# Who rounds off the tokens, and a first refill in two halves, at the heads of three expert stages

**Profile.** How to read it: one execution, slowest core, us unless ns; L and a number is a source line. 1 busy time by engine, 2 the same in 40 slices (tenths; PEclk the granted TensorE clock), 3 DMA queues, 4 the chain that set the end, 5 groups by cost and what they waited for, 6 DMA issues and landing times.

```text
span 1771.3 us, 18844 instructions
## 1 busy us (share of the span) xinstructions
PE 1696.1 (96%) x8222; PEld 857.3 (48%) x8222; DVE 326.0 (18%) x770; ACT 285.6 (16%) x535; POOL 64.7 (4%) x92
## 2 busy tenths in 40 slices
PE   8999999989998999999998989999999999899996
PEld 7764443333433776543333333356544454565653
DVE  1340000000000325100000000031224132322222
ACT  2301110101010222110010101123240110122212
POOL 4000000000000101000000000040000000100000
PEclk9999999999999999999999999999999999899999
DMA  9878999999999936899999999995343426389996
GB/s 329 298 285 359 430 426 427 428 427 427 427 427 417 355 131 250 352 427 428 427 428 428 426 428 427 421 335 198 142 142 131 154 95 251 129 340 425 424 425 264
DMA packets 84498, 597.32 MB, mean 337 GB/s; under 512 B 5720, under 2 KB 14672, under 8 KB 51376
## 3 DMA queue, kind: packets, MB, share of 16 engines
q1 hardware_dynamic: 80848, 586.28, 81.5%
q0 software_dynamic: 3552, 9.65, 1.7%
HBM read 594.86 MB, written 1.05 MB: 336 GB/s over the span
## 4 chain that ended last, share of the span: by engine, by line
PE 66%; issue 18%; DMA 13%; DVE 1%; ACT 1%; POOL 0%; SPq 0%; POOLq 0%; DVEq 0%
PE psum L713 29%; PE psum L507 15%; DMA ring<-in_w_gate_dram 10%; PE psum L539 8%; DMA ring<-in_w_up_dram 3%; PE psum L701 3%; PE psum L746 2%; PE psum L546 2%; PE psum L566 1%; PE psum L662 1%; PE psum L579 1%; PE psum L594 1%; PE psum L767 1%; PE psum L499 1%; PE psum L606 0%
## 5 line engine op out<-in xcount | busy, mean ns | idle before, releaser
L713 PE MATMUL psum<-ring,xT 128*64 128x512 f32 (+1 forms) x2048 | 424.2, 562 | 35.6 <-DMA ring<-in_w_up_dram 18.8
L713 PEld LDWEIGHTS psum<-ring,xT 128*64 128x64 f32 x2048 | 147.0, 137 | 285.4 <-issue 248.9
L507 PE MATMUL psum<-ring,xT 128*128 128x512 f32 x592 | 258.5, 593 | 2.2 <-DVE work L2060 1.5
L713 PE MATMUL psum<-ring,work 128*64 128x512 f32 x1056 | 234.9, 593 | 2.9 <-ACT work L1355 1.4
L507 PEld LDWEIGHTS psum<-ring,xT 128*128 128x128 f32 x592 | 111.1, 190 | 136.9 <-issue 133.5
L1910 DVE TENSOR_TENSOR work<-work,psum 128x512 f32<-128x512 f32 (+1 forms) x48 | 43.5, 907 | 639.0 <-PE psum L713 639.0
L713 PEld LDWEIGHTS psum<-ring,work 128*64 128x64 f32 x1056 | 75.2, 137 | 147.6 <-issue 138.6
L539 PE MATMUL psum<-xT,ring 128*128 128x256 f32 x512 | 113.3, 380 | 1.5 <-DVE xT L1594 1.5
L1355 ACT COPY work<-psum 128x512 f32<-128x512 f32 (+1 forms) x48 | 24.7, 515 | 525.2 <-PE psum L767 525.2
L539 PEld LDWEIGHTS psum<-xT,ring 128*128 128x128 f32 x512 | 96.1, 190 | 15.0 <-DVE xT L1594 1.9
L1252 ACT ACTIVATE work<-psum 128x512 f32<-128x512 f32 (+1 forms) x86 | 49.5, 589 | 226.2 <-PE psum L507 119.0
(11 more groups left out here) (275 smaller groups left out, 1273.1 us busy)
## 6 DMA issues: line engine op xcount, KB each, us to landing
ring<-in_w_gate_dram SPq DMA_DIRECT2D x53, 2048.0 KB, 22.3
ring<-in_w_up_dram SPq DMA_DIRECT2D x53, 2048.0 KB, 24.4
ring<-in_w_down_dram SPq DMA_DIRECT2D x52, 2048.0 KB, 23.8
ring<-in_w_in_dram SPq DMA_DIRECT2D x16, 2048.0 KB, 9.7
ring<-in_w_exp_up_dram SPq DMA_DIRECT2D x16, 2048.0 KB, 20.6
ring<-in_w_exp_down_dram SPq DMA_DIRECT2D x11, 2048.0 KB, 22.3
work<-in_w_gate_dram SPq DMA_DIRECT2D x9, 2048.0 KB, 16.2
work<-in_w_exp_gate_dram SPq DMA_DIRECT2D x9, 2048.0 KB, 17.4
```

Source lines behind the costliest of these rows:

```text
L507: ins = pe.matmul(b[:, cols_at[0]:cols_at[1]], lhsT=lhsT(c), rhs=rhs(c), start=(c == order[0]), stop=(c == order[-1]))
L713: ins = pe.matmul(to[part * CAP:(part + 1) * CAP, 0:n], lhsT=lhsT, rhs=w[:, half * n:(half + 1) * n], start=first, stop=last)
```

**Timings so far.**

- median of 3 runs: 1771.41 us (1768.65 to 1774.07)
- profiled execution, its own time: 1773.05 us, span 1771.3 us
- TensorE busy: 1696.1 us (96%)
- VectorE, ScalarE, GpSimd busy: 326.0, 285.6, 64.7 us
- DMA: 597.32 MB, mean 337 GB/s; 427 GB/s through most of the three expert stages
- TensorE waiting for weights at L713 in the first two expert stages: 18.8 us for w_up in 16 waits, 10.5 us for w_gate in 8

**Computes.**

```python
def expert_block(args):                      # first block, in each of its two layers, top 2 of 16 experts
    xblk, e = args
    return (jax.nn.silu(xblk @ w_gate[e]) * (xblk @ w_up[e])) @ w_down[e]
...
def _hierarchical_moe(h, w_rg, b_rg, w_re, b_re, w_gate, w_up, w_down):    # second block
    ...
    grp_p = jax.nn.softmax((t @ w_rg + b_rg).astype(jnp.float32), axis=-1)
    grp_w, grp_idx = lax.top_k(grp_p, 1)
    ...
    top_w, top_idx = lax.top_k(jax.nn.softmax(in_grp, axis=-1), MOE_TOP_K)
    top_w = top_w / jnp.sum(top_w, axis=-1, keepdims=True) * grp_w
    ...
    for g in range(g_n):
        a = jnp.einsum('td,edf->tef', t, w_gate[g])
        u = jnp.einsum('td,edf->tef', t, w_up[g])
        hid = jax.nn.silu(a) * u * combine[:, g, :, None]
        out = out + jnp.einsum('tef,efd->td', hid, w_down[g])
...
x = x + _hierarchical_moe(_rmsnorm(x, g_ffn[l]), ...)
return _rmsnorm(x, g_final)
```

**Change tried.** In the last stage both subtractions x - x_hi move from GpSimd to VectorE: the first right after the RMS norm, the second behind a copy of transposed tokens and ahead of the routing. ScalarE's two copies to x_hi come ahead of one of its copies of transposed tokens instead of behind it. In all three stages the load into the place of piece 0 is issued as two loads of 1 MB: the first when TensorE has read half of piece 0 (new semaphore `half`), the second when it has read all of it; TensorE waits for both when it comes to that piece. So that the half is read sooner, gather and gate products are mixed differently at the head of each stage.

```diff
+                self.split = self.last.index(0)
...
-                def gather(g, part, to):
+                def gather(g, part, to, first=0, end=None):
...
-                    for c in range(n):
+                    for c in range(first, end or n):
...
-                    ins.then_inc(sem("gathered"), 1)
+                    if end is None:
+                        ins.then_inc(sem("gathered"), 1)
...
                     pe.wait_ge(*ph.there(i, B))
+                    if i == ph.split and not ph.more:
+                        pe.wait_ge(sem("early"), B["early"] + 16)
...
                         if b == per - 1:
                             ins.then_inc(sem("used"), 1)
+                        elif b == per // 2 - 1 and ph.at(matrix, e, q) == 0 and not ph.more:
+                            ins.then_inc(sem("half"), 1)
...
                     gather(0, 1, y_bank)
+                    pe.wait_ge(sem("xe"), plus(1, B["xe"]))
+                    up("gate", g_bank, 0, range(2))
                     gather(0, 2, u_bank)
                     pe.wait_ge(sem("xe"), plus(2, B["xe"]))
-                    up("gate", g_bank, 0, range(2))
+                    up("gate", g_bank, 0, range(2, 4))
                     gather(0, 3, m_bank)
-                    up("gate", g_bank, 0, range(2, 4))
                     pe.wait_ge(sem("xe"), plus(4, B["xe"]))
                     up("gate", g_bank, 0, range(4, DC))
                     gather_next(-1, y_bank)
                 elif first == 0:
                     gather(0, 0, m_bank)
-                    gather(0, 1, y_bank)
+                    gather(0, 1, y_bank, 0, 2)
                     pe.wait_ge(sem("xe"), plus(1, B["xe"]))
-                    up("gate", g_bank, 0, halves[0])
+                    up("gate", g_bank, 0, range(2))
+                    gather(0, 1, y_bank, 2)
+                    up("gate", g_bank, 0, range(2, 4))
                     gather_next(-1)
                     up("gate", g_bank, 0, halves[1])
...
+            for c in range(TC):
+                act.wait_ge(S("norm"), NORM_AT["ffn"] - TC + 1 + c)
+                act.copy(x_hi[:, c, :], x[:, c, :]).then_inc(S("x_hi"), 1)
             took[0] += 1
             empty(xT[:, 4:8, P:2 * P], "xT")
             took[0] += 2
-            for c in range(TC):
-                act.wait_ge(S("norm"), NORM_AT["ffn"] - TC + 1 + c)
-                act.copy(x_hi[:, c, :], x[:, c, :]).then_inc(S("x_hi"), 1)
             routed(3)
...
+            def rounded_off(c):
+
+                dve.wait_ge(S("x_hi"), c + 1)
+                dve.tensor_tensor(x_lo[:, c, :], x[:, c, :], x_hi[:, c, :].bitcast(F32), ALU.subtract).then_inc(S("x_lo"), 1)
+
+            rounded_off(0)
+            turned_twice = lent[0] + 1
             b = borrow()
             dve.tensor_copy(xT[:, 0:4, P:2 * P], b.rearrange("p (a b) -> p a b", a=4)).then_inc(S("xT_v"), 1)
+            dve.wait_ge(S("a_full"), turned_twice)
+            rounded_off(1)
             count = route_2(3)
...
-            for c in range(TC):
-                pool.wait_ge(S("x_hi"), c + 1)
-                pool.tensor_tensor(x_lo[:, c, :], x[:, c, :], x_hi[:, c, :].bitcast(F32), ALU.subtract).then_inc(S("x_lo"), 1)
...
-                    if ph.last[i] >= 0:
+                    early = i == ph.split and not ph.more
+                    if early:
+                        sp.wait_ge(sem("half"), B["half"] + 1)
+                    elif ph.last[i] >= 0:
                         sp.wait_ge(sem("used"), plus(ph.last[i] + 1, B["used"]))
...
+                    if early:
+                        sp.dma_start(ph.room(i)[:, 0:2048], half(0)).then_inc(sem("early"), 16)
+                        sp.wait_ge(sem("used"), B["used"] + 1)
+                        sp.dma_start(ph.room(i)[:, 2048:], half(1)).then_inc(sem("piece%d" % ph.place[i]), 16)
```

More of the change, by code:

```diff
@@ L333, in __init__ @@
                 self.per = dict(used=self.pieces, silu=E, h=E, t_full=E, hT=E, y=2 * E if pairs else E, y_lo=2 * E if pairs else 0, slot_gate=E // 2 if pairs else 0,
-                                pick=TC * E // self.group, pickg=2 * E, gathered=E, xe=E, pick_turned=E // 2 if pairs else E, pickT=E // 2 if pairs else E, scattered=4, shift=1, piece=16 * self.pieces // RAW, tail=16)
+                                pick=TC * E // self.group, pickg=2 * E, gathered=E, xe=E, pick_turned=E // 2 if pairs else E, pickT=E // 2 if pairs else E, scattered=4, shift=1, piece=16 * self.pieces // RAW, tail=16, half=1, early=16)
                 times = MORE if more else 1
@@ L2346, in load, with half @@
                     src = src.rearrange("(b p j) n -> p b (j n)", p=P, j=j)
-                    if i < ph.pieces - 1 or ph.more:
+                    def half(k):
+                        return src[:, k] if src.shape[1] > 1 else src[:, 0, k * 2048:(k + 1) * 2048]
+                    if early:
+                        sp.dma_start(ph.room(i)[:, 0:2048], half(0)).then_inc(sem("early"), 16)
+                        sp.wait_ge(sem("used"), B["used"] + 1)
+                        sp.dma_start(ph.room(i)[:, 2048:], half(1)).then_inc(sem("piece%d" % ph.place[i]), 16)
+                    elif i < ph.pieces - 1 or ph.more:
                         dst = ph.room(i).rearrange("p (b n) -> p b n", b=src.shape[1])
@@ L2350, in load @@
                     else:
-                        for half, name in enumerate(("piece%d" % ph.place[i], "tail")):
-                            part = src[:, half] if src.shape[1] > 1 else src[:, 0, half * 2048:(half + 1) * 2048]
-                            sp.dma_start(ph.room(i)[:, half * 2048:(half + 1) * 2048], part).then_inc(sem(name), 16)
+                        for k, name in enumerate(("piece%d" % ph.place[i], "tail")):
+                            sp.dma_start(ph.room(i)[:, k * 2048:(k + 1) * 2048], half(k)).then_inc(sem(name), 16)
                 for q in range(ph.nq):
```

**Outcome.** The kernel needs nearly the same time, 0.31% less.

The changed kernel takes 1765.34 us (median of 9 runs, 1764.33 to 1767.05); the kernel before, in 9 runs beside it, 1770.65 us (1768.65 to 1774.07). The ratio is 0.9969, with a 95% interval of 0.9959 to 0.9979: 5.3 us less. Run again on another occasion, beside 16 runs of the kernel before, it took 0.9974 of its time (0.9965 to 0.9983). The profiled execution of before (1773.05 us) was 2.4 us slower than its median, that of after (1764.78 us) 0.6 us faster, so the two traces lie 8.3 us apart and the kernels 5.3.

A forecast was written before the change was run, and what follows sets the result against it. TensorE and the 427 GB/s weight stream run side by side; each stage ends with the stream. Routing 2.5 us and clock 3.1 us make 5.6, halves add nothing: 1771.4 - 5.6 gives 1765.8; predicted 1766.0 us, range 1762.5 to 1770.5.

The forecast's parts named there:

- The routing, 2.5 us sooner with GpSimd's subtraction out of its way: Last stage: with the subtraction on VectorE before the router's logits arrive, routing ends 0.6 + 2.1 = 2.7 us sooner, say 2.5.
- the shorter wait keeps it at 1.00: Last stage: TensorE's granted clock no longer falls to 0.50, so slot matmuls and gathers take 3.1 us less.
- 1.6 us had been forecast to be left: Last stage: TensorE's wait ahead of the slot matmuls shrinks from 4.1 us to about 1.6.
- predicted 1.15 less: Last stage: slot matmuls, 2.3 us at clock 0.50, take half at 1.00.
- predicted 2.15 less: Last stage: gathers up to 1550.1, 4.3 us at clock 0.50, take half at 1.00.
- The sum of the head, 5.6 us: Last stage: first use of piece 0, and all loads behind it, come 5.6 us sooner.
- loading the place of piece 0 in two halves brings nearly nothing: First stage: earlier first load only waits for the second, whose release does not move; nothing added, 0 to 1.5 us in range.
- at most 0.2 us had been predicted: Last stage: loads stand 4.7 us apart and a piece needs 4.9, so the halves can bring 0.2 us.
- The way to a slower kernel: Clock falls anyway, VectorE's subtractions delay transposes and logits, mixed order makes TensorE wait at heads: about 1773 us; slower, chance 0.04.

**Why the prediction was right, and where it was not.**

Predicted were 1766.0 us, from 1762.5 to 1770.5; measured were 1765.34 us. The main cause of the gain is that GpSimd no longer subtracts while VectorE does the routing of the last stage. With the subtraction moved to VectorE, and nothing of the split refill, the kernel took 1766.21 us where the whole change took 1766.37 and the kernel before 1770.53. In the trace that kernel's head, from the RMS norm to the load that follows piece 0, is 5.6 us shorter: 2.6 us because two operations of VectorE are no longer held, and 3.0 us because TensorE, no longer kept idle for 4.1 us, does its slot matmuls and gathers at full clock.

**The routing, 2.5 us sooner with GpSimd's subtraction out of its way: right.** Before, two 128x4 operations of VectorE took 0.75 and 2.31 us and ended as GpSimd's first and second subtraction did (1536.58 and 1538.88, against 1536.55 and 1538.86); with VectorE subtracting ahead of the logits they take 0.23 and 0.22 us (0.15 had been put down for them), and logits to choice of experts takes 3.78 us instead of 6.39, 2.6 us less. It is GpSimd's timing and not its share of the work that counts: with only ScalarE's two copies moved ahead, so that GpSimd subtracted 3 us earlier and was done before the routing, the kernel took 0.9984 of the time before (0.9975 to 0.9992), beside 0.9986 (0.9978 to 0.9995) for the subtraction on VectorE. The Trainium skill's page "SBUF — State Buffer", section "Who interferes with whom", says that VectorE and GpSimd share a pair of ports as an exclusive lock, that `tensor_scalar` can need it and that `tensor_reduce` never does; the trace agrees on both, as the held operations are `tensor_scalar`, and two `tensor_reduce` took 0.16 and 0.17 us in the same stretch.

**The clock: the step "the shorter wait keeps it at 1.00" failed, the saving did not.** The granted clock (0.50 is 1.2 GHz, 1.00 is 2.4) fell in every trace taken, the shorter wait or not. What changed is for how long: 10.2 us in the two traces in which TensorE stood idle for 4.1 and 2.4 us ahead of the slot matmuls, 3.4 us in the six in which it stood idle for 1.5 us or not at all. The mean granted clock of all executions says the same: 0.9944 before, 0.9961 with the whole change. In the changed kernel those 3.4 us lay in dummy matmuls, whose result nothing uses; slowed, they took 4.52 us instead of 2.82 and filled the wait, of which 1.6 us had been forecast to be left. So the slot matmuls and the gathers ran at full clock as the sum had it: choice of experts to first gather took 3.06 us instead of 4.10 (predicted 1.15 less, got 1.04). The gathers and first gate products, in their old order with the subtraction on VectorE, took 8.05 instead of 10.05 us (predicted 2.15 less, got 2.00). Where the fall lies is luck of the execution: in four of five traces with a short wait and the usual dummies it lay in the dummies ahead of the slot matmuls; in the fifth, another execution of the kernel with only the subtraction moved, the clock stayed at 1.00 through a wait of 1.50 us and the slot matmuls and fell behind them, on two dummies and the first gathers, and the head took 24.96 us instead of 24.11. With eight more dummy matmuls in the wait and GpSimd left as it was, the half clock also lasted 3.4 us; the head was 2.2 us shorter in the trace, but the kernel took 0.9995 of the time before (0.9986 to 1.0003), so that this part of the gain reaches the end by itself is not shown. The Trainium skill's page "TensorE: Matmul & The Clock Gate", section "What's actually happening", says that the clock of TensorE has just these two states; the trace agrees, as each whole microsecond inside a fall shows 0.50 and those outside show 1.00.

**The sum of the head, 5.6 us: right for the subtraction, 1.1 us too much for the whole change.** The stretch from the RMS norm to the load after piece 0 went from 29.73 to 24.11 us with the subtraction alone, 5.6 us; with the mixed gathers and gate products it ends at 25.17. The price of the mix was left out of the sum. TensorE comes to the third part of the gate products before ScalarE has copied the tokens and waits 0.68 us; the other 0.4 us lie in the added switches between the two kinds of matmul. In the first stage, where the mix makes TensorE wait for nothing, it still is done with piece 0 0.3 us later (7.70 us after the first gather instead of 7.36).

**That loading the place of piece 0 in two halves brings nearly nothing: right.** Halves and mix with GpSimd subtracting as before took 1.0002 of the time before (0.9994 to 1.0011). In the first stage the bytes that had come in the 20 us after the first gather, summed over windows of 1 us, were 6.51 MB before and 6.47 after: the half comes sooner, and the load behind it still waits for piece 1. For the last stage at most 0.2 us had been predicted. From the load after piece 0 to the end the three traces with halves took 213.3 to 213.7 us, the five without 214.2 to 215.5; but with the mix that load itself goes out 1.1 us later. From the first gather to the end, which holds both, the whole change took 222.8 and 222.4 us and the subtraction on VectorE alone 222.3 and 223.2: no net gain that these traces can show. In the first stage the traces with halves took 441.6 to 441.7 us and those without 441.6 to 443.3; as the subtraction alone is at 441.60 too, eight traces don't tell a small gain there from scatter.

**The way to a slower kernel, only in part.** It had three parts: the clock falls all the same, the subtractions hold up the logits, and the mix makes TensorE wait. The clock did fall, but in the changed kernel's traces where it cost nothing. VectorE's two subtractions, 1.23 and 1.22 us (1.1 estimated), did not hold up the logits, which came 9.20 us after the start of the RMS norm, 9.19 before. The mix did make TensorE wait, 0.68 us in the last stage.

**What of the 5.6 us reached the end.** The whole change gained 5.3 us in one set of runs and 4.2 in the other, the subtraction alone 2.6 and 4.3. The first two stages vary by 1.8 and 1.4 us between the eight traces, and the medians of the same kernel beside the kernel before by as much. That the measured 5.3 us met the predicted 5.6 is in part luck: the head of the whole change gained only 4.6 in its trace, and on the other occasion the kernel gained 4.2. Whether a part of the head's gain is lost further on is not shown, and stays open.

**What to carry to other kernels.**

Look for tiny VectorE operations whose time ends when a GpSimd operation ends; move GpSimd's work out of that stretch, to another engine or just to another time. A wait of TensorE ahead of a burst of matmuls can cost twice, in itself and in a longer time at the lower clock (10.2 us here with waits of 2.4 and 4.1 us, 3.4 us with 1.5 or none), so a shortened wait should be priced with both. An earlier load into a queue buys nothing if the next release is as late as before and the queue was keeping up with the releases; ask when the second and the third load can go, not only the first. A reordering made for the sake of that load has a price of its own, 1.1 us here.

**What the runs showed of the hardware that I had not expected.**

- The granted clock fell once for 3.4 us even where TensorE had run matmuls without a gap since 1528.7, dummies from 1533.1 on (whole change; the clock was at half from about 1533.8 to 1537.2): the timeline shows TensorE busy and the window shows 0.50. In the kernel with halves alone it fell twice, for 3.4 us (from 1534.4) and then for 6.8 us (from 1541.2); before the second fall TensorE had stood idle for 2.4 us, at 1.00, and had been back at work for 0.6 us.
- GpSimd's subtraction of 128x1024 f32 takes 2.35 us with VectorE's routing beside it and 3 us sooner, where VectorE does little but one copy (4.66 us for the two each time), and VectorE's 1.22 to 1.23 us. The Trainium skill's page "GPSIMD Engine Reference", section "4.1 Engine selection", says about twice as slow for two inputs; this is 1.9 times.
- VectorE's copy from PSUM (128x512, 0.69 us) was not slowed at all in the middle of GpSimd's subtraction.
